# Three 256-column products per weight tile become one of 512 and one of 256 in the second block's feed-forward

### What does this kernel compute?

```python
hid = jax.nn.silu(jnp.einsum("bsd,df->bsf", x, w_gate[i])) * \
    jnp.einsum("bsd,df->bsf", x, w_up[i])
```

### What was edited?

The two parts of the features now lie side by side for each block of 128 features (`X_PARTS`), so that one product of 512 columns multiplies the high weights by both; its result fills a whole PSUM bank, high by high in the first half, high by low in the second. The product of the low weights with the high features (256 columns) is added to the first half. A group takes four banks instead of two, and two groups all eight. ScalarE now copies the second half of the four banks out for both groups, VectorE adds the first half to it, and the sigmoid and the product follow from SBUF.

```diff
+WIDE_BY_TILE = [(m, kind) for m in range(4) for kind in (HH, LH)]
+WIDE_BY_KIND = [(m, kind) for kind in (LH, HH) for m in range(4)]
...
-    X_HI, X_LO = own("x_hi", 22528, DC, T), own("x_lo", 26624, DC, T)
+    X_PARTS = own("x_parts", 22528, DC, 2, T)
+    X_HI, X_LO = X_PARTS[:, :, 0, :], X_PARTS[:, :, 1, :]
...
+        def by_wide_parts(n, parts, b, i, step, ready):
+            for s in range(4):
...
+                        both = parts[:, kc, :, :].rearrange("p a t -> p (a t)")
+                        order = WIDE_BY_KIND if k == 0 else WIDE_BY_TILE
+                        for m, kind in order:
+                            cols = slice(m * P, (m + 1) * P)
+                            begin, end = kc == 0 and kind == order[0][1], kc == DC - 1 and kind == order[-1][1]
+                            if kind == LH:
+                                ins = mm(PS[:, b + m, 0:T], w_lo[:, 2 * half + k, cols], parts[:, kc, 0, :], start=begin, stop=end,
+                                         skip_group_check=True)
+                            else:
+                                ins = mm(PS[:, b + m, :], w_hi[:, k, cols], both, start=begin, stop=end, skip_group_check=True)
...
-                by_parts(slot0("ffn2", j), 4, x_hi, x_lo, banks_free("ffn2", j, i, 1), i, 8, ready=READY["x1"] if j == 0 else None)
+                by_wide_parts(slot0("ffn2", j), X_PARTS, 2 * banks_free("ffn2", j, i, 1), i, 8, READY["x1"] if j == 0 else None)
... ScalarE
-                split(slot0("ffn2", j) + 3, 4, i, 8)
+                split(slot0("ffn2", j) + 3 + j, 4 - j, i, 8)
                 if j == 0:
                     group_done("ffn2", 0, i, 8)
-                    A(GU.rearrange("p c t -> p (c t)"), bank2(0), ACT.Sigmoid).then_inc(S("ffn_sig"), 1)
+                    act.wait_ge(S("hid_ready"), i + 1)
+                    A(GU2, PS[:, 0:4, T:2 * T], ACT.Copy).then_inc(S("ffn_sig"), 1)
+                    split(slot0("ffn2", 1) + 3, 1, i, 8)
+                    act.wait_ge(read_out[0], i + PAIR["ffn2", 0][1])
+                    A(GU.rearrange("p c t -> p (c t)"), GU2.rearrange("p c t -> p (c t)"), ACT.Sigmoid).then_inc(S("ffn_sig"), 1)
+            group_done("ffn2", 1, i, 8)
+            A(GU3, PS[:, 4:8, T:2 * T], ACT.Copy).then_inc(S("ffn_sig"), 1)
... VectorE
                     if j == 0:
-                        v.wait_ge(S("ffn_sig"), i + (at + 1))
-                        tt(flat(GU2), bank2(0), flat(GU), ALU.mult).then_inc(read_out[0], 1)
-                group_done("ffn2", 2 * at + 1, i, 8)
+                        v.wait_ge(S("ffn_sig"), i * 3 + (3 * at + 1))
+                        tt(GU2, PS[:, 0:4, 0:T], GU2, ALU.add).then_inc(read_out[0], 1)
+                v.wait_ge(S("ffn_sig"), i * 3 + (3 * at + 2))
                 v.wait_ge(read_out[0], i + PAIR["ffn2", 2 * at][1])
-                tt(flat(GU3), bank2(1), flat(GU2), ALU.mult).then_inc(read_out[1], 1)
+                step(tt(flat(GU2), flat(GU2), flat(GU), ALU.mult))
+                v.wait_ge(S("ffn_sig"), i * 3 + (3 * at + 3))
+                tt(GU3, PS[:, 4:8, 0:T], GU3, ALU.add).then_inc(read_out[1], 1)
                 v.wait_ge(read_out[1], i + PAIR["ffn2", 2 * at + 1][1])
+                step(tt(flat(GU3), flat(GU3), flat(GU2), ALU.mult))
```

More of the change, by code:

```diff
@@ L472, in by_parts @@
                                      stop=(kc == last - 1 and kind == order[-1][1]), skip_group_check=True)
+                    ins.then_inc(S("half_used") if half == 0 else w_used, 1)
+        def by_wide_parts(n, parts, b, i, step, ready):
+            for s in range(4):
+                e = SPLIT_AT[n + s]
+                w_lo = ring_parts[:, (n + s) % RING, :].rearrange("p (k c) -> p k c", k=KPS)
+                for half in range(2):
+                    pe.wait_ge(S("lo_ready"), 2 * e + half + 1 + i * 2 * step)
+                    w_hi = high_ring(n + s)[:, 2 * (e % 2) + half, :].rearrange("p (k c) -> p k c", k=KPS // 2)
+                    for k in range(KPS // 2):
+                        kc = s * KPS + 2 * half + k
+                        if ready is not None:
+                            pe.wait_ge(S("parts_ready"), ready + kc + 1)
+                        both = parts[:, kc, :, :].rearrange("p a t -> p (a t)")
[8 more added lines that the diff above has]
+                                ins = mm(PS[:, b + m, :], w_hi[:, k, cols], both, start=begin, stop=end, skip_group_check=True)
                     ins.then_inc(S("half_used") if half == 0 else w_used, 1)
@@ L2461, in ffn2 @@
             with v.Fori(0, trips) as i:
-                t.enter(i, {S("v_step"): 2 if with_columns else 1, S("hid_ready"): 1})
+                t.enter(i, {S("v_step"): 4 if with_columns else 3, S("hid_ready"): 1})
                 for j in range(2):
@@ L2728, in gated_up @@
         def gated_up(k):
-            v.wait_ge(S("ffn_sig"), k + 12)
+            v.wait_ge(S("ffn_sig"), k + 34)
             step(tt(UC[:, 0:4, :], UC[:, 0:4, :], GSIG, ALU.mult))
```

### Where does the old version spend its time?

One profiled execution on the slowest core, in us unless ns is written; L12 is line 12 of the kernel. 1 busy time (PEld: TensorE's weight loads), 2 busy tenths in 40 slices (PEclk: granted clock), 3 DMA queues, 4 the chain that ended last, 5 costly groups with the idle time before them and its releaser, 6 DMA issues.

```text
span 3341.7 us, 71892 instructions
## 1 busy us (share of the span) xinstructions
PE 3212.2 (96%) x30322; PEld 3059.4 (92%) x30322; DVE 2272.0 (68%) x2981; ACT 1517.1 (45%) x1835; POOL 74.1 (2%) x154
## 2 busy tenths in 40 slices
PE   8999899999999999999999999999989999999998
PEld 8998888888898759999999999989879899999998
DVE  8776866565697987877755555665656777777545
ACT  5442454444244035544444444463454555545443
POOL 0000100000000000000000000000000000000000
PEclk9999999999999999999999999999999999999999
DMA  8758723232787445677655555534424455555554
GB/s 327 266 205 326 282 90 109 76 120 75 283 335 269 184 139 214 240 288 293 259 188 194 199 201 201 189 129 166 161 102 164 164 190 195 193 188 192 198 197 156
DMA packets 94146, 664.19 MB, mean 199 GB/s; under 512 B 10353, under 2 KB 10993, under 8 KB 15346
## 3 DMA queue, kind: packets, MB, share of 16 engines
q1 hardware_dynamic: 74736, 540.05, 44.7%
q0 software_dynamic: 14400, 104.86, 8.1%
q10 hardware_dynamic: 4802, 16.12, 1.2%
HBM read 654.70 MB, written 6.29 MB: 198 GB/s over the span
## 4 chain that ended last, share of the span: by engine, by line
PE 87%; DVE 8%; ACT 2%; issue 1%; DMA 1%; ACTq 0%; SPq 0%; DVEq 0%
PE ps L470 65%; PE ps L441 4%; PE ps L669 4%; PE ps L649 2%; PE ps L500 2%; DVE ring_parts L1849 1%; DVE work L1872 1%; DVE work L2125 1%; PE ps L651 1%; PE ps L652 1%; PE ps L654 1%; PE ps L655 1%; PE ps L513 1%; DVE ring_parts L1857 1%; PE ps L662 1%
## 5 line engine op out<-in xcount | busy, mean ns | idle before, releaser
L1849 DVE TENSOR_TENSOR ring_parts<-ring,ring_hi 128x1024 fp32r<-128x1024 f32 x864 | 1038.2, 1223 | 659.9 <-ACT ring_hi L1170 645.4
L1170 ACT ACTIVATE ring_hi<-ring 128x1024 fp32r<-128x1024 f32 x864 | 907.7, 1059 | 1101.5 <-PE ps L470 1048.5
L470 PE MATMUL ps<-h_lo,ring_hi 128*128 128x256 f32 x2624 | 567.1, 277 | 0.0
L470 PE MATMUL ps<-h_hi,ring_parts 128*128 128x256 f32 x2112 | 419.0, 279 | 16.2 <-DVE h_lo L1879 8.5
L470 PEld LDWEIGHTS ps<-h_lo,ring_hi 128*128 128x128 f32 x2624 | 421.6, 189 | 0.0
L470 PE MATMUL ps<-h_hi,ring_hi 128*128 128x256 f32 x2112 | 413.4, 277 | 0.0
L470 PE MATMUL ps<-x_lo,ring_hi 128*128 128x256 f32 x1664 | 358.6, 277 | 0.0
L470 PEld LDWEIGHTS ps<-h_hi,ring_parts 128*128 128x128 f32 x2112 | 322.1, 189 | 20.1 <-issue 10.2
L470 PE MATMUL ps<-x_hi,ring_parts 128*128 128x256 f32 x1664 | 325.9, 277 | 6.7 <-DVE x_lo L1879 5.8
L470 PE MATMUL ps<-x_hi,ring_hi 128*128 128x256 f32 x1664 | 324.9, 277 | 0.0
L470 PEld LDWEIGHTS ps<-h_hi,ring_hi 128*128 128x128 f32 x2112 | 320.1, 189 | 0.0
(11 more groups left out here) (479 smaller groups left out, 5405.7 us busy)
## 6 DMA issues: line engine op xcount, KB each, us to landing
ring<-in_weights SPq DMA_DIRECT2D x511, 1024.0 KB, 4.8
work<-in_ada POOLq DMA_DIRECT2D x96, 1024.0 KB, 7.0
work<-in_c_row POOLq DMA_DIRECT2D x4, 1024.0 KB, 6.8
gate_store<-gate_out ACTq DMA_DIRECT2D x8, 512.0 KB, 6.1
work<-gate_store ACTq DMA_DIRECT2D x2, 2048.0 KB, 19.5
resid<-in_lora ACTq DMA_DIRECT2D x9, 256.0 KB, 5.3
resid<-in_x SPq DMA_DIRECT2D x4, 512.0 KB, 5.9
resid<-in_x ACTq DMA_DIRECT2D x1, 2048.0 KB, 28.1
```

What stands on the lines that cost most here:

```text
L470: ins = mm(o, w_lo[:, 2 * half + k, cols] if kind == LH else w_hi[:, k, cols], lo(kc) if kind == HL else hi(kc), start=(kc == 0 and m % 2 ...
L1170: A(high_ring(n)[:, 2 * (e % 2) + half, :], ring[:, n % RING, half * (SLOT // 2):(half + 1) * (SLOT // 2)], ACT.Copy)\
L1849: tt(lo, x, high_ring(n)[:, e % 4, :].bitcast(F32), ALU.subtract).then_inc(S("lo_ready"), 1)
```

### How fast was the old version?

| quantity | before |
|---|---|
| median of 3 runs (lowest to highest) | 3346.8 us (3343.18 to 3353.68) |
| profiled execution, its own time | 3343.04 us |
| span of its trace | 3341.7 us |
| mean granted TensorE clock | 0.988 |
| TensorE products busy | 3212.2 us (96%), 30322 products |
| TensorE weight loads busy | 3059.4 us (92%) |
| VectorE busy | 2272.0 us (68%) |
| ScalarE busy | 1517.1 us (45%) |

### Did it help?

Change in run time: +0.37%.

| quantity | before | after |
|---|---|---|
| median (lowest to highest, 8 runs each) | 3347.55 us (3343.18 to 3353.68) | 3359.94 us (3356.07 to 3362.21) |
| profiled execution, its own time | 3343.04 us | 3356.07 us |
| span of its trace | 3341.7 us | 3354.8 us |
| TensorE products | 30322 | 28914 |

The change makes the kernel slower: the ratio is 1.0037, with a 95% interval of 1.0028 to 1.0046, or 12.4 us between the medians. TensorE issues 1408 products fewer and is busy 13.5 us longer (3225.7 us after 3212.2 us).

What follows compares the result with a forecast made beforehand. TensorE's products were taken to bound the kernel; +6.2 us by measured product times, against 9.3 us given back if each product has a fixed price, came to about zero: 3346 us, range 3336 to 3357 us.

Steps and rivals of the forecast that it cites:

- TensorE's dense stream of products: From 1361 us on, TensorE's unbroken 538.73 us of 4751 products, 113.4 ns each, was said to bound the kernel.
- the weight part that this might have made late: At a trip's end, VectorE's next weight part moves from 1487.63 to about 1490; TensorE should not wait.
- the price of a weight tile: In the changed stage, three products per weight tile become two: 340.0 to 344.4 ns by measured rates, +6.2 us in all.
- about zero: Net effect expected on TensorE in the changed stage, as the 512-wide price, measured streaming weights, may lie between.
- a fixed price of each product: 6.6 ns beyond 106.7 ns for 256 columns; if fixed per product, 1408 fewer products give back 9.3 us.
- the prediction's own split: A 256-column product's time on TensorE split into 106.7 ns for its columns and the remaining 6.6 ns.
- The way to a slower kernel: Four-bank reading delays a low part 1 to 1.5 us in 11 trips, plus 231 ns rows: about 3366 us; slower 0.21.

### Why was the prediction wrong?

Forecast were 3346 us, no change that counts, and a range of 3336 to 3357 us. Measured were 3359.94 us, slower by 0.37% (0.28% to 0.46%), outside the range.

**What set the time: right.** The prediction said that only TensorE's dense stream of products counts in this stage and that TensorE would not wait for the longer read-out. With the wide product issued as two narrow ones and all the rest of the change kept, the kernel took 3347.46 us against 3347.08 us before (the interval of the ratio is 0.9994 to 1.0013). So no cost of the four banks, the side-by-side layout and the extra copies and additions shows. VectorE's work between two weight parts at a trip's end grew from 4.03 to 6.62 us, near the 2.4 us more that were forecast, and the weight part that this might have made late was in time: TensorE was busy for all of three stretches of 80 us.

**The step that failed: the price of a weight tile.** For each 128x128 weight tile the prediction put three products of 256 columns (340.0 ns) against one of 512 and one of 256 at 344.4 ns at most, and expected less, "about zero" in the sum. In the changed kernel the pair takes 348.3 ns. Over the stage's 1408 tiles that is +11.7 us of the 12.4 us measured, and it is the main cause: TensorE itself gets through the same 768 columns more slowly when 512 of them go in one product.

Half of it was in sight. With every product of the stage made 512 columns wide, on the very buffer of the change, a product took 230.8 ns, nearly as in another stage of the old kernel (231.1 ns). With the 113.3 ns of a narrow one that makes 344.1 ns, or 5.8 us in all. The prediction had this number and talked it down, because the buffer is aligned and because a fixed price of each product (it took 6.6 ns, over 106.7 ns for 256 columns) would have been saved 1408 times. Neither held: with a fixed price of each product and one price for every column, a wide product would take less than two narrow ones (226.7 ns), and it takes 4.2 ns more. By the prediction's own split it lies 17.5 ns over its columns (213.3 ns), more than twice 6.6. The Trainium skill (TensorE: Matmul & The Clock Gate, Back-to-back issue gap) gives 262 cycles for 256 columns and 518 for 512 at the full clock, as the gap of a product by itself: six cycles over one a column at both widths. This trace disagrees: at the granted clock of 1.00 (the 2.4 GHz level) 113.3 ns are 272 cycles and 230.8 ns are 554.

The other half, 4.2 ns a tile or 5.9 us, was not thought of: mixing the widths. In the changed order narrow and wide products together take longer than the sum of each alone. Most of this lies in three of every eight tiles, where the widths alternate one by one: a pair takes 353 ns there, against about 346 ns in the other five, which go in runs of five. Ordered in runs of eight of one width, the same products took 343.3 ns a tile, less than the 344.1 ns of the sum, and the kernel 3350.76 us; in runs of four they took 351.6 ns and 3362.86 us. The order alone thus moved the kernel by 12 us. It is not a fixed price per change of width, since runs of four have fewer changes than the order of the change and cost more. The two halves are thus an account of this order, and what inside TensorE makes it so stays open.

**The range.** The price of 344.4 ns was taken as the bad end of the stream, when it was the one measured value at hand. The way to a slower kernel, 3366 us with a chance of 0.21 for over 0.3%, was put down mainly to weight parts made late by VectorE, which was not the risk.

### What carries over to other kernels?

Fewer, wider products saved no time here by being fewer. Measure the distance between starts at each width in a dense stream, in the order to be used, before counting on it. Where only a stream of products bounds a stage, undo the width alone and keep the rest, to see at once whether the read-out costs anything. Where two widths must be mixed, try orders: here runs of eight were 12 us faster than runs of four, for the same products.

### What did the runs show of the hardware?

- In streams of one width of these rounded products, columns in a product of 512 cost more than in products of 256: 230.8 ns for 512 against 113.3 ns for 256, 0.451 ns and 0.443 ns a column, at a granted clock of 1.00.
- Narrow products alone keep one pace in both layouts tried: 2.720 us for 24 of them, with two or four banks a group, features side by side or apart. Both had the same order of products, so no other order of narrow products was measured.
- A stream of two widths depends on its order: 2.747 us for the same eight wide and eight narrow products in runs of eight, 2.787 us in the order of the change and 2.813 us in runs of four. The pace is as steady with VectorE busy 78% as with 60% of a stretch (62.48 and 47.89 of 80 us).
